# Inverse square roots by logarithm and exponential on ScalarE, and eight low halves moved to VectorE

**Profiler page.** The page is one execution under the profiler, slowest core; times in us unless marked ns, Lnnn a source line. Parts: engine busy times, 40 slices in busy tenths (PEclk is TensorE's granted clock), DMA queues, the critical chain, the costliest instruction groups (busy, mean ns, idle before and its releaser), DMA issues.

```text
span 2406.1 us, 41252 instructions
## 1 busy us (share of the span) xinstructions
PE 2254.8 (94%) x16556; PEld 2089.2 (87%) x16556; DVE 1537.6 (64%) x2647; ACT 1077.2 (45%) x1983; POOL 813.6 (34%) x738
## 2 busy tenths in 40 slices
PE   6999999899989999999799899997999999888998
PEld 5878679889987787699799899987899999887997
DVE  5866567598777765686898764377644644437443
ACT  4554322455446453323555544414544544445443
POOL 2441102136435531121255243244442343132441
PEclk9999899999999998999999999998999999999999
DMA  6773248546765742386367655643456556533554
GB/s 223 199 196 103 94 169 300 185 147 214 251 227 152 215 134 84 134 293 241 132 219 247 209 169 183 185 138 116 163 186 179 172 184 182 164 123 132 184 180 127
DMA packets 121949, 429.27 MB, mean 178 GB/s; under 512 B 14959, under 2 KB 16927, under 8 KB 121632
## 3 DMA queue, kind: packets, MB, share of 16 engines
q1 hardware_dynamic: 94208, 333.80, 41.8%
q0 software_dynamic: 27408, 91.77, 13.1%
q10 hardware_dynamic: 144, 1.07, 0.1%
HBM read 425.48 MB, written 1.10 MB: 177 GB/s over the span
## 4 chain that ended last, share of the span: by engine, by line
PE 84%; DVE 10%; ACT 4%; issue 2%; POOL 0%; DMA 0%; SPq 0%; DVEq 0%; ACTq 0%
PE bank L375 21%; PE bank L377 21%; PE bank L376 20%; PE bank L740 5%; PE bank L365 3%; PE bank L463 2%; DVE u L1544 2%; DVE ring_lo L1556 2%; PE bank L440 1%; DVE std L1580 1%; PE bank L455 1%; PE bank L557 1%; PE bank L394 1%; ACT ring_hi L885 1%; PE bank L599 1%
## 5 line engine op out<-in xcount | busy, mean ns | idle before, releaser
L375 PE MATMUL bank<-x_hi,ring_hi 128*128 128x256 f32 (+2 forms) x3040 | 885.2, 291 | 47.5 <-DVE x_lo L2194 13.9
L1556 DVE TENSOR_TENSOR ring_lo<-ring,ring_hi 128x1024 fp32r<-128x1024 f32 (+1 forms) x436 | 585.3, 1344 | 486.1 <-ACT ring_hi L885 485.9
L376 PE MATMUL bank<-x_lo,ring_hi 128*128 128x256 f32 (+2 forms) x3040 | 873.8, 287 | 0.0
L377 PE MATMUL bank<-x_hi,ring_lo 128*128 128x256 f32 (+2 forms) x3040 | 873.4, 287 | 0.0
L885 ACT ACTIVATE ring_hi<-ring 128x1024 fp32r<-128x1024 f32 (+1 forms) x550 | 567.2, 1034 | 327.4 <-PE bank L377 245.5
L2311 POOL TENSOR_TENSOR ring_lo<-ring,ring_hi 128x1024 fp32r<-128x1024 f32 (+1 forms) x156 | 398.4, 2554 | 773.8 <-ACT ring_hi L885 497.6
L375 PEld LDWEIGHTS bank<-x_hi,ring_hi 128*128 128x128 f32 x3040 | 584.2, 192 | 67.2 <-issue 28.8
L377 PEld LDWEIGHTS bank<-x_hi,ring_lo 128*128 128x128 f32 x3040 | 584.8, 192 | 0.0
L376 PEld LDWEIGHTS bank<-x_lo,ring_hi 128*128 128x128 f32 x3040 | 583.2, 192 | 0.5
L377 PE MATMUL bank<-hid_hi,ring_lo 128*128 128x256 f32 (+1 forms) x1056 | 299.8, 284 | 0.0
L375 PE MATMUL bank<-hid_hi,ring_hi 128*128 128x256 f32 (+1 forms) x1056 | 298.6, 283 | 0.0
(11 more groups left out here) (316 smaller groups left out, 2932.7 us busy)
## 6 DMA issues: line engine op xcount, KB each, us to landing
ring<-in_w_gu SPq DMA_DIRECT2D x192, 512.0 KB, 3.5
ada_ring<-in_ada POOLq DMA_DIRECT2D x144, 512.0 KB, 5.0
ring<-in_w_in SPq DMA_DIRECT2D x136, 512.0 KB, 4.4
ring<-in_ffn_up SPq DMA_DIRECT2D x104, 512.0 KB, 3.5
ring<-in_w_down SPq DMA_DIRECT2D x64, 512.0 KB, 3.5
ring<-in_w_branch SPq DMA_DIRECT2D x32, 512.0 KB, 4.3
ring<-in_ffn_down SPq DMA_DIRECT2D x32, 512.0 KB, 5.0
ring<-in_w_down SPq DMA_DIRECT2D x32, 384.0 KB, 3.3
```

The lines of the kernel that those rows point to most:

```text
L375: pe.matmul(b[:, cs], ring_hi[:, i_hi, c0], x1, start=first and k == 0, stop=False)
L376: pe.matmul(b[:, cs], ring_hi[:, i_hi, c0], x2, start=False, stop=False)
L377: m = pe.matmul(b[:, cs], ring_lo[:, i, c0], x1, start=False, stop=last and k == nk - 1)
L1556: dve.tensor_tensor(ring_lo[:, i, 0:cols], ring[:, i, 0:cols], ring_hi[:, n % HIGH, 0:cols].bitcast(f32), ALU.subtract).then_inc(split(n)[ ...
```

**Old kernel.**

| what | before |
|---|---|
| median of 3 runs | 2411.84 us (2411.57 to 2415.27) |
| the profiled execution | 2407.98 us, span 2406.1 us |
| TensorE matmuls busy | 2254.8 us (94%) |
| VectorE busy | 1537.6 us (64%) |
| ScalarE busy | 1077.2 us (45%) |
| GpSimd busy | 813.6 us (34%) |
| granted TensorE clock, mean | 0.971 |
| chain that ended last | TensorE 84%, VectorE 10%, ScalarE 4%, issue 2% |
| a low half on VectorE (line 1556) | 436 of them, mean 1344 ns |
| a low half on GpSimd (line 2311) | 156 of them, mean 2554 ns |
| table loads on ScalarE | 34 at line 878, 4 at line 1025, 1283 ns each |

**Computes.**

```python
def rms_norm(x, g):
    y = xf * lax.rsqrt(jnp.mean(xf * xf, axis=-1, keepdims=True) + EPS)
    return y * g

def _conv_ffn / swiglu:            # D_MODEL 1024, D_FF 2816
    (act(h @ w_gate) * (h @ w_up)) @ w_down

x = first_block(x, ...)            # 272 tokens: mixers A, B, C, D, merge, conv ffn, twice
return second_block(x, ...)        # 256 tokens: swiglu, conv or moba mixers, swiglu, twice
```

**Patch.** Each root becomes a logarithm and an exponential on ScalarE, exp(-log(x)/2), and the reciprocal on VectorE goes (there are 39 of these roots, 31 of them by `root`). The table calls are altered to match: those for the square root now name the logarithm or are gone, and so are several for the exponential. PSUM banks of the sums are free after the logarithm. In each of the six feed-forwards, the low halves of the first eight slabs (j < 4) are all made by VectorE, where GpSimd made one in four.

```diff
         def low_by(n):
+            name = STREAM[n][0]
+            if name[0] in ("up", "gu") and name[2] < 4:
+                return dve_
             return pool_ if n % 3 == 2 and mixing(n) or n % 4 == 3 and not mixing(n) else dve_
...
             def root(b, i, name, dim, cs, *reader):
                 act.wait_ge(*at(pe_, "norm", *name))
                 before(("std", i), dve_, *reader)
-                act.activation(std[:, i, cs], bank[b][:, cs], ACT.Sqrt, scale=1.0 / dim, bias=eps_ap).then_inc(*sig(act_, "std", *name))
+                act.activation(std[:, i, cs], bank[b][:, cs], ACT.Ln, scale=1.0 / dim, bias=eps_ap).then_inc(*sig(act_, "log", *name))
+                act.wait_ge(*at(act_, "log", *name))
+                act.activation(std[:, i, cs], std[:, i, cs], ACT.Exp, scale=-0.5).then_inc(*sig(act_, "inverse", *name))
...
                 decay_logs(l, 0)
-                use_tables(ACT.Exp)
                 vt_a_of(l, 0)
...
                 halves(("bq", l, 1))
-                use_tables(ACT.Sqrt)
                 latent_squares(l)
...
                 low_root(7, 1, ("kvlat", l), 128)
-                use_tables(ACT.Exp)
                 copy(("bk", l, 1), "k_b", k_b[:, :], ("k", ("B", l, 1)), (dve_, "ko2", ("B", l, 1), 1))
...
                 decay_logs(l, 1)
-                use_tables(ACT.Exp)
+                use_tables(ACT.Ln)
...
                     if j == KD - 1:
-                        use_tables(ACT.Sqrt)
+                        use_tables(ACT.Ln)
...
-            def recip(i, name, cs=ALL):
-                dve.wait_ge(*at(act_, "std", *name))
-                dve.reciprocal(std[:, i, cs], std[:, i, cs]).then_inc(*sig(dve_, "recip", *name))
-                dve.wait_ge(*at(dve_, "recip", *name))
+            def inverse_root(i, name, cs=ALL):
+                dve.wait_ge(*at(act_, "inverse", *name))
                 return std[:, i, cs]
```

More of the change, by code:

```diff
@@ L382, in first_slab @@
                 i, i_hi = begin(name)
-                ps = claim(NB, act_, "std", *norm_name)
+                ps = claim(NB, act_, "log", *norm_name)
                 for k in range(KD):
@@ L427, in norm_gathered @@
             def norm_gathered(name, last, cs=ALL):
-                ps = claim(NB, act_, "std", *name)
+                ps = claim(NB, act_, "log", *name)
                 pe.wait_ge(*at(dve_, "gathered", *name))
@@ L561, in norm_a @@
             def norm_a(l, hd):
-                norm(6 + hd % 2, ("oa", l, hd), [hd], [("sqa", ("A", l, hd))], (act_, "std", "oa", l, hd))
+                norm(6 + hd % 2, ("oa", l, hd), [hd], [("sqa", ("A", l, hd))], (act_, "log", "oa", l, hd))
             def norm_b(l, p, hh):
-                norm(6 + hh, ("ob", l, p, hh), [4 + 2 * p + hh], [("sqb", ("B", l, p), hh)], (act_, "std", "ob", l, p, hh))
+                norm(6 + hh, ("ob", l, p, hh), [4 + 2 * p + hh], [("sqb", ("B", l, p), hh)], (act_, "log", "ob", l, p, hh))
             def latent_q(l, hd):
@@ L681, in mixers @@
                 project(("bk", l, 1), ALL, (act_, "k", B[1]))
-                norm(6, ("qlat", l), [6, 7], [("sqlat", l, 0), ("sqlat", l, 1)], (act_, "std", "qlat", l))
-                norm(7, ("kvlat", l), [5], [("sqlat", l, 2)], (act_, "std", "kvlat", l))
+                norm(6, ("qlat", l), [6, 7], [("sqlat", l, 0), ("sqlat", l, 1)], (act_, "log", "qlat", l))
+                norm(7, ("kvlat", l), [5], [("sqlat", l, 2)], (act_, "log", "kvlat", l))
                 chunk_states(B[0])
@@ L802, in conv_mixers @@
                 for j in range(4):
-                    b = claim(2 + j, act_, "ln_std", j)
+                    b = claim(2 + j, act_, "ln_log", j)
                     pe.wait_ge(*at(dve_, "ya", j))
@@ L896, in low_root @@
                 act.wait_ge(*at(pe_, "norm", *name))
-                act.activation(low_stat[i], bank[b][:, 0:T], ACT.Sqrt, scale=1.0 / dim, bias=eps_ap).then_inc(*sig(act_, "std", *name))
+                act.activation(low_stat[i], bank[b][:, 0:T], ACT.Ln, scale=1.0 / dim, bias=eps_ap).then_inc(*sig(act_, "log", *name))
+                act.wait_ge(*at(act_, "log", *name))
+                act.activation(low_stat[i], low_stat[i], ACT.Exp, scale=-0.5).then_inc(*sig(act_, "inverse", *name))
             def root(b, i, name, dim, cs, *reader):
@@ L1486, in conv_mixers @@
                     act.wait_ge(*at(pe_, "var", j))
-                    act.activation(std[:, j, 0:N2], bank[2 + j][:, 0:N2], ACT.Sqrt, bias=eps_ap).then_inc(*sig(act_, "ln_std", j))
+                    act.activation(std[:, j, 0:N2], bank[2 + j][:, 0:N2], ACT.Ln, bias=eps_ap).then_inc(*sig(act_, "ln_log", j))
+                    act.wait_ge(*at(act_, "ln_log", j))
+                    act.activation(std[:, j, 0:N2], std[:, j, 0:N2], ACT.Exp, scale=-0.5).then_inc(*sig(act_, "ln_inverse", j))
                 for j in range(4):
@@ L1658, in latents @@
                 dve.tensor_scalar(nsk, par(l, "sinks", 0, 8), -1.0, None, ALU.mult).then_inc(*sig(dve_, "nsk", l))
-                rs = recip(2, ("top", l))
+                rs = inverse_root(2, ("top", l))
                 scaled(("lat", l, 0), rs)
@@ L1679, in latent_norms @@
             def latent_norms(l):
[L1680 to L1683, removed]
+                dve.wait_ge(*at(act_, "inverse", "kvlat", l))
                 for x in range(2):
@@ L1760, in finish_a @@
             def finish_a(l, hd):
-                rs = recip(hd, ("oa", l, hd))
+                rs = inverse_root(hd, ("oa", l, hd))
                 stt(br[:, hd, :], br[:, hd, :], par(l, "subln"), rs, ALU.mult, ALU.mult, "oan", l, hd)
@@ L1767, in finish_b @@
                 o = br[:, 4 + 2 * p + hh, :]
-                rs = recip(2 * p + hh, ("ob", l, p, hh))
+                rs = inverse_root(2 * p + hh, ("ob", l, p, hh))
                 stt(o, o, par(l, "gla_norm"), rs, ALU.mult, ALU.mult, "obn", l, p, hh)
@@ L2004, in ffn @@
                     gather(("out", l), ("sqo", l), j - 1, cs)
-                rs = recip(0, ("out", l), cs)
+                rs = inverse_root(0, ("out", l), cs)
                 for k in range(KD):
@@ L2008, in ffn @@
                 low_halves("up", l, 0, 0)
-                rs = recip(1, ("ffn", l), cs)
+                rs = inverse_root(1, ("ffn", l), cs)
                 def divided(*ks):
@@ L2070, in ffn @@
                     gather(("down", l), ("sqd", l), j - 1, fs)
-                rs = recip(0, ("down", l), fs)
+                rs = inverse_root(0, ("down", l), fs)
                 if l < DEPTH - 1:
@@ L2108, in sublayer_input @@
             def sublayer_input(s, cut):
-                rs = recip(0, ("in2", s), TEXT)
+                rs = inverse_root(0, ("in2", s), TEXT)
                 base = (s // 3) * 72 + (s % 3) * 24
@@ L2231, in conv_mixers @@
                 for j in range(4):
-                    dve.wait_ge(*at(act_, "ln_std", j))
-                    dve.reciprocal(std[:, j, 0:N2], std[:, j, 0:N2]).then_inc(*sig(dve_, "ln_rs", j))
-                    dve.wait_ge(*at(dve_, "ln_rs", j))
+                    dve.wait_ge(*at(act_, "ln_inverse", j))
                     stt(y[:, j, 0:N2], y[:, j, 0:N2], par2("ln_g", j), std[:, j, 0:N2], ALU.mult, ALU.mult, "ln", j)
@@ L2295, in vector_program @@
             swiglu(3)
-            rs = recip(0, ("in2", 6), TEXT)
+            rs = inverse_root(0, ("in2", 6), TEXT)
             for k in range(KD):
```

**Forecast.** The prediction took the kernel to be bound by TensorE, busy 94% of the span. Its terms summed as 10 + 5 + 3 - 4 = 14 us slower, near 2425 us; it forecast 2424 us, range 2400 to 2446 us.

**After the run.** Slower: a run takes 1.8% more time than it did.

The changed kernel took 2457.24 us (median of 4 runs, 2449.66 to 2459.32) against 2412.57 us (4 runs): a ratio of 1.0178 (95% interval 1.0154 to 1.0201), about 45 us slower. The profiled execution has a span of 2454.2 us, 48.1 us more than before.

The account below looks back on a forecast made before the run.

Parts of the forecast that it names:

- the tables reload: Mixers' roots: logarithm and exponential share no loaded tables, each root needs up to two loads, 16 more per layer.
- a single norm on the chain: Norm on the chain: 0.48 + 1.28 + 0.43 = 2.19 us against 2.24 us, so nothing gained.
- loads at the other norms: Norms outside the mixers and layer norm: unprimed table loads add about 3 us.
- the low halves: Feed-forward starts: moving them to VectorE removes at most 6.2 us of TensorE waits, adds twelve passes; 4 us gained.
- ScalarE's extra work in the mixers: Mixers: about 20 us more loads per layer, of which 3 to 7 us reach the end, 10 us in all.
- the layer norm: Its four roots in a row go from about 8 us to 14 us (8 loads, 8 short passes): 5 us lost.
- The other side: Whole kernel: exponential finds its tables after the logarithm, or gaps swallow loads; about 2390 us; chance of faster 0.22.

**Why the prediction was right about the direction and wrong about the size.**

The forecast was 2424 us, about 12 us slower than the 2411.84 us known then, in a range from 2400 to 2446 us; its sum was 14 us slower, which is nearer 2426. The kernel took 2457.24 us, 45 us slower. That it would be slower, and by table loads, was right; one term of the sum was sized four times too small.

**The main cause.** The logarithm and the exponential of a root were served by different table sets, so each of the 39 roots brings one or two loads of 1.28 us on ScalarE: 96 loads in the whole kernel in place of 39. With the set that holds both functions loaded by name, and nothing else changed, the kernel had 35 loads and took 2389.2 us: without the loads it is 68 us faster, the 45 us of the loss and the 23 us that the change gains without them. With the kernel before left as it was but for two loads ahead of each of the mixers' twenty roots, it took 2453.5 us, 41 us slower. The loads alone are enough for nearly all of it, and without them nothing of the loss is left.

**Right: that the tables reload, and how often.** The trace before showed a load in front of a logarithm that followed an exponential, and a load again behind it. The prediction counted 16 loads more in the mixers of each layer, and that is what came (22 in place of 6; 20 of them stand at the ten roots, where four had done).

**Right: a single norm on the chain gains nothing.** The forecast was 0.48 + 1.28 + 0.43 us in place of 0.48 + 1.76. The chain of the changed kernel at the first swiglu (start us, us, what):

```profile
1402.36 0.47 ACT std L909
1402.85 1.28 ACT L911
1404.14 0.42 ACT std L911
1404.59 0.44 DVE y L1614
```

0.47 + 1.28 + 0.42 = 2.17 us: the load has taken the reciprocal's place. With the joint set the same chain is

```profile
1357.67 0.48 ACT std L911
1358.17 0.42 ACT std L913
1358.62 0.44 DVE y L1618
```

which is 0.90 us, and the 1.3 us per norm that the idea was worth appear. The prediction put 3 us for loads at the other norms and 4 us to be gained by the low halves, 1 us gained together. Everything outside the stretches with several roots in a row sums to -1.5 us, so the two terms together were about right; no run separates them cleanly.

**Wrong: the step that failed, how much of ScalarE's extra work in the mixers reaches the end.** The prediction took 20 us of loads per layer, trusted ScalarE's gaps and the slabs that TensorE is ahead, and let 3 to 7 us of it through: 10 us for both layers. It was an estimate, with no row behind it. In the profiled executions the mixers lost 24.8 us in layer 0 and 17.0 us in layer 1, 42 us in all; this term, 32 us more than forecast, is nearly the whole error. Two things were left out. First, the roots do not stand spread over the layer but six nearly in a row: in layer 1, 12 loads and 12 passes are 12 x 1.28 + 6 x (0.49 + 0.43) = 21 us of ScalarE almost without a gap, in a stretch that took 24 us before. The gaps elsewhere don't help, and the order of TensorE's program is fixed: its next sums of squares want the bank that a logarithm still reads (2.10 us waited), and the chunk states of head B want the bank of the last one (6.45 us, where the kernel before waited 0.67 us for its last square root). The halves made ahead do not help against a bank that isn't free. Second, in and after such a wait the granted clock is down: 1.00 ahead of the two waits, 0.50 through the longer and for the first 6 us of work behind it. Over this stretch TensorE was idle 7.9 us longer and busy 3.6 us longer, with the same matmuls; over the mixers of both layers 25.7 us and 16.1 us. So more than a third of the 42 us was no wait at all, and the prediction had no term for it. The loads put in alone, with the square roots kept, gave much the same picture in this stretch, a wait of 5.5 us and a clock of 0.72.

**Undersized: the layer norm.** Its four roots in a row were to go from 8 us to 14 us, put into the sum as 5 us; the stretch lost 7.8 us. The chain in the changed kernel is all ScalarE:

```profile
1687.54 1.28 ACT L1492
1688.83 0.42 ACT std L1492
1689.27 1.28 ACT L1490
1690.56 0.47 ACT std L1490
1691.05 1.28 ACT L1492
...
1699.81 1.28 ACT L1495
```

TensorE's longest wait grew from 12.5 us to 18.4 us. That these 5.9 us lie near the forecast is partly luck. Before, the chain here was four reciprocals of 1.76, 1.67, 1.68 and 1.67 us on VectorE, each with a multiplication of about 0.5 us, 9.4 us with the first square root. The other square roots ran beside them on ScalarE, and so did the load for the SiLU that follows:

```profile
1648.77 1.28 ACT L1490 ACT_TABLE_LOAD   x1
```

Now ScalarE does all of it in a row: the four roots take 12.7 us (1687.07 to 1699.79 us), 3.3 us more, and the load for the SiLU and its passes come behind them, 2.6 us more, which the prediction had not counted. Of the other 1.9 us of the stretch 1.0 is idle time of TensorE and 0.9 slower matmuls.

**The low halves: right in size here, for a reason that does not hold.** They were to give 4 us, out of the 6.2 us that TensorE waited for GpSimd's low halves. Moved alone, in the kernel before, they gave a ratio of 1.0 (0.999 to 1.001), and TensorE still waited 7.9 us for GpSimd's. So those waits were not at the slabs that were moved. Beside the changed roots, leaving them on GpSimd gave 2462.92 us in place of 2457.24, and waits of 12.0 us in place of 4.5: there they save waits that the kernel before did not have. The twelve more passes on VectorE cost little, since the passes that write the divided input became shorter by about as much (812 to 529 ns).

**The other side.** The strongest way to a faster kernel was named as "the exponential finds its tables after the logarithm", at about 2390 us. That kernel, made by loading the joint set, took 2389.2 us; that the change as made would not have it was read rightly from the trace before. The 1.3 us per norm stands in the chain above. That the sum, fifteen norms and 4 us for the low halves, came out so near is not shown term by term, and may be luck in part: the low halves alone gave nothing.

**What to carry to other kernels.**

Before two functions are put back to back on ScalarE, look in the trace for a table load between them; if there is one, ask for a set that holds both by name, or the load eats what the change saves. See also what the second engine hid: at the layer norm the load for the next function had run beside VectorE's reciprocals, and with all of the root on ScalarE it came onto the chain. Cost extra work on an engine by the stretch in which it stands and by the order of the engine that waits, not by its idle share over the layer: in one stretch of 24 us ScalarE got 15 us more to do, and 11.5 us of it reached the end, though the engine was busy only 45% of the whole span. And add the clock to each new wait of TensorE: in that stretch slower matmuls were about a third of the loss, and in all the mixers 16 of 42 us.

**What the runs showed of the hardware.**

A switch of tables cost 1.283 us, the same for all 96 loads, and the next pass began at once (load at 901.99 us, pass at 903.28 us). The Trainium skill, ScalarE: Activation LUTs, section "What ACT_TABLE_LOAD costs", gives 1283 ns for the load, with which this trace agrees, and adds a drain of about 1380 ns for a total of 2.66 us; here no drain shows between a pass of `root`, the load and the next pass.

These waits of TensorE cost more than their length. The granted clock was 1.00 from 905 to 911 us, with TensorE busy, and 0.50 from 914 to 926 us, through the wait of 6.45 us and the first 6 us of work behind it. The 32 small matmuls for the chunk states that came first took 2.66 us; in the kernel before, behind a wait of 0.67 us and at a clock of 1.00, the same 32 took 1.52 us.

A VectorE pass over the same tiles was not always equally long: 48 passes that write the divided input (128x256) took a mean of 812 ns where GpSimd made one in four of the first low halves of a feed-forward, and 529 ns where it made none of them, with all else left as it was (with the changed roots and GpSimd's share kept it was 633 ns). Why they differ no run here shows.
